# State steps packed four in three slots, no tail slots, and casting DMA packets of 1024 elements

### What is the reference?

```python
def trunk_layer(x, mod, h0_f, h0_b, p):
    shift_m, scale_m, gate_m, shift_f, scale_f, gate_f = jnp.split(mod, N_MOD, axis=-1)   # silu(c) @ w_ada + b_ada
    h = rmsnorm(x, p["g_pre_mix"]) * (1.0 + scale_m) + shift_m
    u_a, v_a, u_b = jnp.split(h @ p["w_in"], [D_CHUNK, 2 * D_CHUNK], axis=-1)
    y_a = chunk_mlp_mixer(u_a, v_a, ...)          # u * (w_s @ rmsnorm(v) + b_s), chunks of 128
    y_b, hf, hb = s5_mixer(u_b, ...)              # complex scans both ways, then
    # y = gelu(C h + d * u); y = y * sigmoid(y @ w_glu + b_glu)
    mix = concat([rmsnorm(y_a), rmsnorm(y_b)]) @ p["w_out"]
    x = x + gate_m * rmsnorm(mix, p["g_post_mix"])
    h = rmsnorm(x, p["g_pre_ffn"]) * (1.0 + scale_f) + shift_f
    f = jnp.square(jax.nn.relu(h @ p["w_ff1"])) @ p["w_ff2"]
    return x + gate_f * rmsnorm(f, p["g_post_ffn"]), hf, hb
```

### What was edited?

Two steps a slot are done in every third slot from slot 8 to 31 (32 steps in 24 slots), and one in each of slots 32 to 63. Slots 64 to 71 are gone. The input projections of groups 0 to 7 start at slots 0, 6, 12, 18, 24, 32, 40 and 48 instead of every eighth slot. The gate's weights and the reloads of y, which slots 64, 67 and 71 issued, are issued after the last slot. ScalarE's decay tiles are made one slot after the step that frees them. The largest run in one packet of a casting DMA is 4096 bytes read (1024 elements) instead of 8192.

```diff
@@ -204,16 +204,26 @@
 
 
     LAG = 8
-    SLOTS = 64 + LAG
+    SLOTS = 64
+
+    def steps(t):
+
+        if t < LAG:
+            return []
+        return list(range((t - LAG) * 4 // 3, (t - LAG + 1) * 4 // 3)) if t < 32 else [t]
+
+    UB_AT = (0, 6, 12, 18, 24, 32, 40, 48)
 
     def ub_of(t):
 
-        gt, i = divmod(t - LAG + 8, 8)
-        return (gt, i) if 0 <= gt < 8 and i < 4 else None
-
-
-
-    PACKET = 8192
+        for gt, t0 in enumerate(UB_AT):
+            if t0 <= t < t0 + 4:
+                return gt, t - t0
+        return None
+
+
+
+    PACKET = 4096
 
     def flat(tile):
         return tile.rearrange("p k n -> p (k n)")
@@ -950,18 +960,18 @@
             rec2(P)
         rec1(2)
         for t in range(LAG, SLOTS):
-            s = t - LAG
-            gt, i = divmod(s, 8)
-            if i == 4 and gt < 7:
-                shuffle(gt + 1)
-            if i == 6 and gt < 7:
-                toeplitz(gt + 1)
-            if s % 2 == 0 and 2 <= s and s // 2 + 2 < 32:
-                rec1(s // 2 + 2)
-            if s % 2 == 1 and 7 <= s and (s - 7) // 2 + 3 < 32:
-                rec2((s - 7) // 2 + 3)
-            if s % 2 == 1 and s >= 5:
-                store_y((s - 5) // 2)
+            for s in steps(t):
+                gt, i = divmod(s, 8)
+                if i == 4 and gt < 7:
+                    shuffle(gt + 1)
+                if i == 6 and gt < 7:
+                    toeplitz(gt + 1)
+                if s % 2 == 0 and 2 <= s and s // 2 + 2 < 32:
+                    rec1(s // 2 + 2)
+                if s % 2 == 1 and 7 <= s and (s - 7) // 2 + 3 < 32:
+                    rec2((s - 7) // 2 + 3)
+                if s % 2 == 1 and s >= 5:
+                    store_y((s - 5) // 2)
             if t == 20:
                 e.wait_ge(pe_.sem, pe_["v", 15])
                 head_load(0)
@@ -970,34 +980,34 @@
             if t >= 37 and t % 4 == 1 and t < 57:
                 e.wait_ge(dv.sem, dv["Z", t - 34])
                 head_load((t - 25) // 4)
-            if t in (67, 71):
-                e.wait_ge(pe_.sem, pe_["U", 31])
-                for k in range(2):
-                    sy = C("st_y2_%d" % k, 16)
-                    e.wait_ge(sy.sem, sy[24 + k])
-                for u, q in ((0, 0), (0, 1)) if t == 67 else ((0, 2), (1, 0), (1, 1), (1, 2)):
-                    yg_load(e, u, q)
+        e.wait_ge(pe_.sem, pe_["U", 31])
+        for k in range(2):
+            sy = C("st_y2_%d" % k, 16)
+            e.wait_ge(sy.sem, sy[24 + k])
+        for u, q in ((0, 0), (0, 1), (0, 2)):
+            yg_load(e, u, q)
         for P in (30, 31):
             store_y(P)
+        for q in range(3):
+            yg_load(e, 1, q)
 
     def pool_main(e):
         done, dv, ac, pe_ = C("m_pool"), C("m_dve"), C("m_act"), C("m_pe")
         for t in range(LAG, SLOTS):
-            s = t - LAG
             pool_pieces(e, t, t + 1)
-            if s % 2 == 0:
-                P = s // 2
-                e.wait_ge(dv.sem, dv["scan", s])
-                if P >= 2:
-                    e.wait_ge(pe_.sem, pe_["y", P - 2])
-                for w in range(2):
-                    done.inc(e.tensor_tensor(out=q_view(s, w), in0=s_view(s), in1=tab(s, w, 0), op=ALU.mult), ("q", s))
-            if 32 <= t < 64:
+            for s in steps(t):
+                if s % 2 == 0:
+                    P = s // 2
+                    e.wait_ge(dv.sem, dv["scan", s])
+                    if P >= 2:
+                        e.wait_ge(pe_.sem, pe_["y", P - 2])
+                    for w in range(2):
+                        done.inc(e.tensor_tensor(out=q_view(s, w), in0=s_view(s), in1=tab(s, w, 0), op=ALU.mult), ("q", s))
+            if t >= 32:
                 pool_u(e, t - 32)
-            if t == 64:
-                pool_acc(e, 31)
-                e.wait_ge(pe_.sem, pe_["ada", 95])
-                C("ld_wg", 16).inc(e.dma_start(out=flat(WG), in_=w_glu, max_dma_last_dim=PACKET), "wg")
+        e.wait_ge(pe_.sem, pe_["ada", 95])
+        C("ld_wg", 16).inc(e.dma_start(out=flat(WG), in_=w_glu, max_dma_last_dim=PACKET), "wg")
+        pool_acc(e, 31)
 
     def pool_u(e, r):
 
@@ -1121,21 +1131,19 @@
         e.wait_ge(ht.sem, ht["ht", 3, 15])
         e.wait_ge(bt.sem, bt["bt", 7, 1])
         for t in range(SLOTS):
-            s = t - LAG
-            if s == 0:
+            if t == LAG:
                 gen_done(e)
             if ub_of(t):
                 ub(*ub_of(t))
             if t < 32:
                 v(t)
-            elif t < 64:
+            else:
                 uu(t - 32)
-            if s >= 0:
+            for s in steps(t):
                 states(s)
                 if s % 2 == 0 and s >= 4:
                     out((s - 4) // 2)
-            if t < 64:
-                mod(t)
+            mod(t)
             if t < 3:
                 strips(5 + t)
         for P in (30, 31):
@@ -1210,21 +1217,24 @@
                 ub(*ub_of(t))
             if t < 32:
                 v(t)
-            elif t < 64:
+            else:
                 uu(t - 32)
-            if s >= 4 and s % 2 == 0:
-                gelu((s - 4) // 2)
-            if t < 64 and t % 4 == 3:
+            for s in steps(t - 1):
+                if s + 2 < 64:
+                    decay(s + 2)
+            for s in steps(t):
+                if s >= 4 and s % 2 == 0:
+                    gelu((s - 4) // 2)
+            if t % 4 == 3:
                 mod(t)
             if t < 3:
                 act_cs(e, 5 + t)
             if t == 31:
                 e.wait_ge(dv.sem, dv["msv"])
                 done.inc(e.activation(out=smcol(48, 16), in_=smcol(32, 16), func=AF.Sqrt, bias=EPSC, scale=1.0 / 1024.0), "rootv")
-            if 33 <= t < 65:
+            if t >= 33:
                 ya(t - 33)
-            if 0 <= s and s + 2 < 64:
-                decay(s + 2)
+        ya(31)
         for P in (30, 31):
             gelu(P)
 
@@ -1312,11 +1322,12 @@
                 e.wait_ge(done.sem, done.n)
                 wst(0)
                 wst(1)
-            if 32 <= t < 64:
+            if t >= 32:
                 z(t - 32)
                 if t % 2 == 1 and (t - 32) // 2 + 2 < 16:
                     wst((t - 32) // 2 + 2)
-            step(t - LAG)
+            for s in steps(t):
+                step(s)
         q(63)
 
 
```

### What did one profiled run look like?

One profiled execution on the slowest core, in us unless ns is written; L12 is line 12 of the kernel. 1 busy time (PEld: TensorE's weight loads), 2 busy tenths in 40 slices (PEclk: granted clock), 3 DMA queues, 4 the chain that ended last, 5 costly groups with the idle time before them and its releaser, 6 DMA issues.

```text
span 3149.5 us, 44323 instructions; the slowest of 8 cores (3120.5 to 3149.5 us)
## 1 busy us (share of the span) xinstructions
PE 2724.7 (87%) x14899; PEld 1310.8 (42%) x14899; DVE 1790.8 (57%) x2671; ACT 713.3 (23%) x1249; POOL 657.5 (21%) x569
## 2 busy tenths in 40 slices
PE   2416979989767899999999999997799999999994
PEld 1216534444322444444444444443344444444441
DVE  7765344788858666434544545456634545455458
ACT  2237323333335444321000010000210010000100
POOL 3625312355533222100000000001300000000004
PEclk9998989999878999999999999999999999999997
DMA  9985788888673533555455445444654344344434
GB/s 229 209 207 165 146 157 160 174 177 163 139 195 67 174 134 121 135 79 79 73 77 80 74 75 81 75 74 106 181 127 79 70 80 81 72 76 81 75 73 187
DMA packets 134967, 378.47 MB, mean 120 GB/s; under 512 B 20752, under 2 KB 60496, under 8 KB 122720
## 3 DMA queue, kind: packets, MB, share of 16 engines
q0 software_dynamic: 54640, 207.63, 40.1%
q1 hardware_dynamic: 80112, 168.02, 16.4%
HBM read 508.18 MB, written 75.04 MB: 185 GB/s over the span
## 4 chain that ended last, share of the span: by engine, by line
PE 68%; DVE 11%; DMA 8%; issue 5%; POOL 4%; ACT 2%; SPq 1%; DVEq 0%; POOLq 0%; ACTq 0%
PE PS L1740 27%; PE PS L1765 26%; PE PS L1688 3%; PE PS L1038 2%; DMA SB<-w_ada 2%; PE PS L573 2%; PE PS L1049 2%; PE PS L1057 1%; POOL SB L1656 1%; POOL SB L441 1%; DVE SB L1944 1%; DMA ys<-SB 1%; DVE SB L1930 1%; DMA xpos<-SB 1%; DMA SB<-ub 1%
## 5 line engine op out<-in xcount | busy, mean ns | idle before, releaser
L1765 PE MATMUL PS<-SB 128*128 128x512 bf16 x4096 | 902.4, 382 | 52.6 <-DVE SB L1930 40.6
L1740 PE MATMUL PS<-SB 128*128 128x512 bf16 x4096 | 892.5, 380 | 7.3 <-ACT SB L1859 4.2
L1930 DVE TENSOR_TENSOR SB<-PS,SB 128x512 f32<-128x512 f32 x960 | 656.2, 691 | 143.3 <-DVE SB L1930 117.9
L1765 PEld LDWEIGHTS PS<-SB 128*128 128x128 bf16 x4096 | 402.8, 99 | 547.1 <-issue 73.8
L1918 DVE TENSOR_TENSOR SB<-SB 128x512 bf16<-128x512 f32 x256 | 185.3, 726 | 760.8 <-ACT SB L1859 760.8
L1740 PEld LDWEIGHTS PS<-SB 128*128 128x128 bf16 x4096 | 400.8, 98 | 493.5 <-issue 12.6
L1859 ACT ACTIVATE SB<-PS 128x512 f32<-128x512 f32 x256 | 152.4, 598 | 1458.2 <-PE PS L1740 1458.2
L1576 POOL DMA_DIRECT2D SB<-w_ff x128 | 91.5, 715 | 1616.9 <-PE PS L1740 797.7
L1688 PE MATMUL PS<-SB 128*128 128x512 bf16 x1024 | 226.9, 382 | 7.9 <-DMA SB<-w_out 7.9
L433 PE MATMUL PS<-SB 128*128 128x2 bf16 x1536 | 53.4, 164 | 123.4 <-DMA SB<-w_ada 123.4
L1688 PEld LDWEIGHTS PS<-SB 128*128 128x128 bf16 x1024 | 100.9, 99 | 128.6 <-issue 13.2
(11 more groups left out here) (188 smaller groups left out, 2368.4 us busy)
## 6 DMA issues: line engine op xcount, KB each, us to landing
SB<-w_ff POOLq DMA_DIRECT2D x128, 1024.0 KB, 9.7
SB<-w_ada POOLq DMA_DIRECT2D x96, 512.0 KB, 10.8
SB<-xp SPq DMA_DIRECT2D x16, 1024.0 KB, 5.1
ys<-SB SPq DMA_DIRECT2D x16, 1024.0 KB, 4.1
yp<-SB SPq DMA_DIRECT2D x16, 1024.0 KB, 3.9
SB<-rec SPq DMA_DIRECT2D x32, 386.0 KB, 5.8
rec<-SB SPq DMA_DIRECT2D x16, 516.0 KB, 4.1
SB<-xs SPq DMA_DIRECT2D x8, 1024.0 KB, 38.5
```

Source lines behind the costliest of these rows:

```text
L1740: mm = e.matmul(PS[(G * 8 + i) % 4][:, :], lhsT=wv[:, k, (cc % 2) * 128:(cc % 2 + 1) * 128], rhs=HTU[u][k][:, th * 512:(th + 1) * 512], st ...
L1765: mm = e.matmul(PS[4 + n % 4][:, :], lhsT=AT[G % 2][:, cc, t * 128:(t + 1) * 128], rhs=wv[:, cc, (nb % 2) * 512:(nb % 2 + 1) * 512], start ...
L1930: done.inc(e.tensor_tensor(out=fsl, in0=PS[4 + n % 4][:, :], in1=fsl, op=ALU.add), ("f", G, n))
```

### How fast was the old version?

| what | us |
|---|---|
| median of 3 runs | 3148.12 (3148.09 to 3150.32) |
| the profiled execution, by its own time | 3151.09 |
| its span in the profile (slowest core; all: 3120.5 to 3149.5) | 3149.5 |
| busy: TensorE, VectorE, ScalarE, GpSimd | 2724.7, 1790.8, 713.3, 657.5 |
| queue q0 (casting DMAs): 54640 packets, 207.63 MB written | 40.1% of 16 engines |
| start, to about 333 | |
| slots 0 to 63, about 333 to 824; tail, about 824 to 885 | |
| gated linear layer to about 1020, output projection to 1278, MLP to the end | |

### What was expected?

The prediction took TensorE to bound the slots and VectorE the tail. From 3148 us it took 42 for the shorter tail, added 8 for moved matmuls and 5 for waits: 3119 us, range 3098 to 3142.

### Did it help?

New time over old: 0.9977, so close to no change.

The changed kernel takes 3143.8 us (median of 14 runs) beside 3149.44 us of the kernel before in the same comparison. The ratio is 0.9977, 95% interval 0.9966 to 0.9987: about 7 us faster, where 29 were forecast, and outside the range of 3098 to 3142. The profiled execution took 3143.95 us, its span is 3142.4 us. (The medians of all runs include some in which the cores of one die show a lower clock and a longer time; the ratios leave them out.)

A forecast was written before the change was run, and what follows sets the result against it.

The forecast's parts named there:

- The step that failed most: Last slot projection to gated linear layer: a gap of 87.6 us from 823.2 us becomes 45, saving about 42 us.
- What still follows the last step: Before the gated layer: one or two steps and last output, about 40 us; with gate weights and seven y reloads, 45.
- That TensorE sets the pace of the slots: Slots before the change: TensorE sets the pace, busy 161.35 of 170 us, then 229.18 of 249; VectorE paces the tail.
- The slots were forecast at +13 us: Slots: 8 us for matmuls of eight steps moved where TensorE is already full, plus 5 us for waits.
- 5 us for waits in the first half: First half: two steps in a slot and a shuffled input wanted in four and a half slots, not six, cost 5 us.
- That halved packets are neutral, within 10 us: Casting transfers: halved packets carry the same bytes, so no change in time, within 10 us either way.
- The rival, casting transfers slower by a tenth for 3155 us: Slots and start: slower packets stretch both by some 45 us together, giving about 3155 us; chance of slower 0.08.

### Why was the prediction wrong?

The direction was right and the size was four times too large: 7 us where 29 were forecast. The main cause of the small gain, stated outright: the change removed a tail of 38.3 us, but 30.5 us came back. Of these, 11.3 us came back behind the last state step, where stores, reloads and weights that the tail had covered now stand alone; 11.0 in the slots, which took over the tail's work; and 8.2 with the halved packets, 5.5 in the MLP and 2.7 at the start (medians of the eight cores).

**The step that failed most: the last projection was said to end at 823.2 us and the gated layer to start 87.6 us later, which would become 45, so 42 us saved.** The projection read, at 818 us, was not the last projection but the third from last. On the same core the last one ends at 833.6 us, so the stretch was 77.2 us long (910.8 - 833.6); after the change it is 53.2. In the median of the cores it went from 77.9 to 50.9 us: 27 us saved. Of the 15 us missing, some 10 are that misread start and the rest the end of the stretch.

**What still follows the last step was sized too small, at 40 to 45 us.** The stretch from the last projection to the gated layer was 53.2 us on core 7. With the tail gone, the last stores of y, the reload of six of its eight blocks (not seven, as was counted) and 4 MB of gate weights are all issued there. GpSimd's entry to the barrier, its drain, takes 18.2 us on core 7 in the changed kernel where it took 8.8, and ends at 881.1 us; it began just as the gate's weights, issued at 861.9 us, were under way, and these landed 18.5 us later. SyncE's timeline after the last step has its last issues in the same stretch (start, length):

```profile
863.28 12.68 SPq L947 DMA_DIRECT2D ymix<-SB  x8
876.00 7.10 SPq L1336 DMA_DIRECT2D SB<-ymix  x4
```

Its own entry to the barrier ends at 880.3 us. Before the change SyncE's entry was the last on all eight cores, 5.4 to 7.1 us behind GpSimd's. Now GpSimd's drain is the last on all eight: it ends 0.6 to 0.7 us behind SyncE's entry and as much behind the landing of the gate's weights, and TensorE starts some 0.25 us after it. With the new order and packets as before it ends 2.5 to 2.9 us behind SyncE's entry and 3.2 to 3.3 behind the landing, again on all eight. So the barrier now opens just behind the landing of the gate's weights. But in the changed kernel SyncE comes less than 1 us earlier; whether its eight stores, 12.7 us here, would be issued faster without that transfer was not tested, so how much an earlier load would give stays open.

**That TensorE sets the pace of the slots held for the first half, not for the second.** Four input projections (13.8 us of TensorE) left slots 32 to 63, and these took 5.2 us more, not 13.8 less. Three cuts in the new order, with packets as before, show how this half is paced. Taking 20.7 us of TensorE work out of that half shortened it by 8.5 us; 38 us of GpSimd additions, by 14.5; 21.6 us of VectorE work, by 10.0. In the old order the GpSimd cut already gave 12.3 us. So the half is paced by three engines that wait for each other, and work moved off one of them frees about two fifths of itself. In part VectorE and GpSimd hold each other up. Timeline of the kernel before, VectorE, then GpSimd, in one stretch:

```profile
747.74 0.41 DVE L1268 TENSOR_TENSOR SB<-SB 128x256 f32<-128x256 f32 x1
...
759.68 1.50 DVE L1267 TENSOR_TENSOR SB<-SB 128x256 f32<-128x256 f32 x1
761.10 3.14 DVE L1268 TENSOR_TENSOR SB<-SB 128x256 f32<-128x256 f32 x1
```

```profile
747.34 1.66 POOL L419 DMA_DIRECT2D SB<-w_ada  x3
...
759.63 1.27 POOL L1016 TENSOR_TENSOR SB<-SB 128x512 f32<-128x512 f32 x1
760.84 0.60 POOL L419 DMA_DIRECT2D SB<-w_in_c  x1
761.45 1.28 POOL L1007 TENSOR_TENSOR SB<-SB 128x512 f32<-128x512 f32 x1
762.68 1.27 POOL L1016 TENSOR_TENSOR SB<-SB 128x512 f32<-128x512 f32 x1
```

The same subtraction takes 0.41 us while GpSimd only issues transfers, and 3.14 us while GpSimd multiplies and adds. The Trainium skill, page "SBUF — State Buffer", section "Who interferes with whom", says that a VectorE instruction with two SBUF inputs contends with a GpSimd instruction that reads SBUF, and that the port pair is an exclusive lock. The trace agrees: the subtraction ends at 764.2 us, 0.3 us behind the second of the two GpSimd operations (763.95 us).

Two fifths of 13.8 us would still be a gain of 5 to 6 us, and not a loss. What stands against that gain in the traces is above all one wait at slot 32. There VectorE must scale the first spatial weights before TensorE can go on. In the new order it reaches this late, behind the steps done two in a slot. TensorE's next matmuls on core 7, before and after, with the idle time ahead of them:

```profile
585.91 0.38 PE L1065 MATMUL PS<-SB 128*128 128x128 bf16 x4 [0.45 <-DVE SB L1284]
```

```profile
598.02 0.58 PE L1075 MATMUL PS<-SB 128*128 128x128 bf16 x4 [7.39 <-DVE SB L1294]
```

The wait is 7.4 us on all eight cores of the changed kernel, and at most 0.5 us on those of the kernel before. The granted clock was lower behind it, 0.62 in the next 12 us (third number from the end), with TensorE busy throughout.

```profile
598.00:610.00 12.00, 11.98 (x69) 5.61 (x70) 6.04 (x11) 2.74 (x5) 4.23 (x4) 0.62 0.45 133
```

In the median of the cores TensorE's idle time in this half grew from 22.4 to 35.8 us, about half of it by that wait. The clock of the whole half fell from 0.95 to 0.91 on core 7, and the same 512 projection matmuls of the u part took 122.7 us instead of 117.4. No run took the wait away, so what it costs in the end was not tested.

**The slots were forecast at +13 us and measured +11.0, by luck: two errors cancel.** The first 32 slots took up the four moved projections (13.8 us) and the matmuls of eight steps (about 9 us: the three groups of state and output matmuls took 36.2 us for 32 steps in the second half), 23 us together, and grew by only 5.8 us (-8.4 + 14.2). Before, TensorE stood still in slot 8 for 7.5 to 17.3 us (median of the cores 14.6) until the first shuffled input landed; now two projections more are done in slots 6 and 7 in that time, and seven of the eight cores do not wait at all. The forecast did not count this idle time as free, and it added 5 us for waits in the first half. The second half, which was put at no change, gave the opposite error, above.

**That halved packets are neutral, within 10 us, held in the total, with a ratio of 0.9998 for the packets alone, but by costs and gains that meet by chance.** In the old order halved packets cost 4.2 us in the start and 4.6 us in the MLP, and the stage up to slot 8 was 11.9 us shorter, mostly by the wait there. The new order shortens that same stage by itself (63.4 us against 72.1), so with both the gain is had once (63.7), and the two costs, 8 us in the changed kernel, stay. They are clear of chance: six kernels profiled with the old packets have 332.5 to 334.6 us to the first v projection and 1761.6 to 1765.4 in the MLP stage, the two with halved packets 335.3 and 336.8, 1769.0 and 1769.9. With packets as before the new order took 3144.84 us, ratio 0.9982, the same as the change within its interval; the first half is then 3.7 us longer (175.2 against 171.5), and the rest of the difference is not resolved. The transfers did become busier: the queue's share of the 16 engines, in the median of the cores, was 38.3% (old order) and 38.7% (new order) with the old packets and 40.4% in both orders with halved ones, about 5 per cent more time for the same bytes. The Trainium skill, page "DMA: Bandwidth & Descriptors", section "Why small descriptors are slow (HBM only)", puts a fixed overhead of some 3 cycles on each packet, beside one cycle for 32 bytes, and 32 bytes of description on each transfer. For runs of 4096 bytes that is an estimated 3 per cent, and half of it was there before. The measured step of about 5 per cent is larger than the 1.5 that this leaves, and the measurement decides.

Put together: 3119 + 15 (the stretch behind the slots) - 2 (the slots) + 8 (start and MLP) = 3140 us, beside 0.9977 x 3148 = 3141 us measured.

**The rival, casting transfers slower by a tenth for 3155 us, came half true in its premise and not in its time.** The transfers took about 5 per cent more busy time, but slots 0 to 63 did not stretch with them: with halved packets alone they took 477.8 us beside 486.5, and the kernel stayed at a ratio of 0.9998.

### What carries over to other kernels?

Before a tail is priced, find its two ends in the engine's own timeline, and in several cores: the chain of waits lists only what lay on it, and here it hid the last two projections. A tail in which TensorE is busy for a third of the time (16.9 of 51.4 us on core 7) is not all profit when it is folded in; what it covered (stores, reloads, next stage's weights, all behind one barrier) comes to stand alone, here for 11 of 38 us. Doubling an engine's work ahead of a one-off job makes that job late: look at what the other engines need from it next, here 7.4 us at slot 32. Moving work off the engine that is busiest pays only where a cut of that engine's work shows that it paces the stage; here each of three engines returned about two fifths of what was cut.

### What did the runs show of the hardware?

GpSimd needs longer to issue a casting transfer with twice the packets. Groups of slots 32 to 63, core 7, before and after:

```profile
L419 POOL DMA_DIRECT2D SB<-w_ada x29 | 16.5, 574 | 0.0
```

```profile
L429 POOL DMA_DIRECT2D SB<-w_ada x30 | 22.4, 747 | 0.0
```

That is 173 ns more for twice the packets.

GpSimd's drain ahead of a barrier took 15.0 to 18.2 us on the eight cores when the casting transfer of the gate's weights had just been issued, and it ended 0.6 to 0.7 us after that transfer had landed, on every core (3.2 to 3.3 us after it with packets of 8192 bytes). It took 8.8 us on every core in the kernel before, where that transfer had landed already, and 3.7 us there with halved packets.

On core 7 of the changed kernel the granted clock of TensorE was 0.62 in the 12 us behind a wait of 7.4 us, and 1.00 in the 10 us after these.
